# Splitting the down weights in four shared slots, with every low part subtracted on GpSimd

## What was changed

The three extra slots go; unit u of phase ph uses ring slot (u + 2 ph) mod 4, and later chunks are split into a slot shifted to match (`split_slot`). A unit's high part then waits for the unit four before it, or for one of the last four up chunks. The negated copies and the adding transfers go; GpSimd subtracts for all 14 units. The buffers of the sums, their order on VectorE and the waits follow, and one `give` at the end moves ahead of one `low_ple`.

```diff
-ADDED = (8, 10, 12)
-LOW_UNITS = N_UNITS - len(ADDED)
-SUM_AT = (0, 1, 0, 3, 1, 2, 0, 3, 2, 1)
+SUM_AT = (0, 1, 3, 0, 1, 2, 3, 0, 2, 1)
...
+def split_slot(c):
+    return (c + 2 * min((c - C_UP) // PH_CHUNKS, PHASES)) % RING if c >= C_UP else c % RING
...
-        def unit_slot(u):
-            i = u % 7
-            return (ehi[i], elo[i]) if i < 3 else (whi[i - 3], wlo[i - 3])
+        def unit_slot(ph, u):
+            i = (u + 2 * ph) % RING
+            return whi[i], wlo[i]
...
-            def unit_add(ph, u):
-                pool.wait_ge(d_neg, len(ADDED) * ph + ADDED.index(u) + 1)
-                pool.dma_start(unit_slot(u)[1][:, :], ws[SUM_AT[SUM_UNITS.index(u)]][:, :],
-                               accum_op=ALU.add).then_inc(x_low[u], 16)
...
                 for u in range(N_UNITS):
-                    if u in ADDED:
-                        unit_add(ph, u)
-                    else:
-                        unit_low(ph, u)
+                    unit_low(ph, u)
...
             def unit_high(ph, u):
-                if u >= 7:
-                    act.wait_ge(unit_done, N_UNITS * ph + u - 6)
-                elif u >= 3:
-                    act.wait_ge(chunk_done, C_UP + PH_CHUNKS * (ph + 1) - RING + u - 2)
-                elif ph:
-                    act.wait_ge(unit_done, N_UNITS * (ph - 1) + u + 8)
+                if u >= RING:
+                    act.wait_ge(unit_done, N_UNITS * ph + u - RING + 1)
+                else:
+                    act.wait_ge(chunk_done, C_UP + PH_CHUNKS * (ph + 1) - RING + u + 1)
...
-                if u in ADDED:
-                    act.wait_ge(d_hi, N_UNITS * ph + u + 1)
-                    nc.scalar.activation(low[:, :], high[:, :].bitcast(F32), ACT.Copy, scale=-1.0).then_inc(d_neg, 1)
...
                 if pair % PH_PAIRS == PH_PAIRS - 1:
-                    unit_high(pair // PH_PAIRS, 6)
+                    unit_high(pair // PH_PAIRS, 3)
...
-                if n in (3, 5):
-                    dve.wait_ge(act_lo, 2 * (PH_PAIRS * ph + (2 if n == 3 else 3)) + 1)
-                elif n in (2, 4, 6, 7, 8):
-                    dve.wait_ge(d_lo, lows_upto(ph, {2: 2, 4: 5, 6: 6, 7: 7, 8: 9}[n]))
-                elif n == 9:
-                    dve.wait_ge(x_low[8], 16 * (ph + 1))
+                if n in (2, 5):
+                    dve.wait_ge(act_lo, 2 * (PH_PAIRS * ph + (2 if n == 2 else 3)) + 1)
+                elif n >= 3:
+                    dve.wait_ge(d_lo, lows_upto(ph, {3: 2, 4: 5, 6: 6, 7: 7, 8: 9, 9: 8}[n]))
...
-                    if p >= 2:
-                        weight_sum(ph, 2 * p - 3)
+                    if p == 2:
+                        weight_sum(ph, 1)
...
                 low_sums(pair)
+                weight_sum(ph, 3)
                 weight_sum(ph, 4)
...
             low_ple(2)
+            give(PHASES - 1, 6)
             low_ple(3)
-            give(PHASES - 1, 6)
```

More of the change, by code:

```diff
@@ L163, in lows_upto @@
 def lows_upto(ph, u):
-    return LOW_UNITS * ph + u + 1 - sum(x < u for x in ADDED)
+    return N_UNITS * ph + u + 1
 def after_down(c):
@@ L228, in build @@
         alo = at("alo", [P, PH_PAIRS, 7, HALF], BIG + 28 * KB, F32R)
-        ehi = [at(f"ehi{i}", [P, CW], (152 + 4 * i) * KB, F32R) for i in range(3)]
-        elo = [at(f"elo{i}", [P, CW], (164 + 4 * i) * KB, F32R) for i in range(3)]
         held = [at(f"held{i}", [P, CW], (176 + 4 * i) * KB) for i in range(4)]
@@ L343, in build @@
         y_copy = sem("y_copy")
-        w_sum, d_hi, d_neg, d_lo, d_step = (sem(n) for n in ("w_sum", "d_hi", "d_neg", "d_lo", "d_step"))
-        x_low = {u: sem(f"x_low{u}") for u in ADDED}
+        w_sum, d_hi, d_lo, d_step = (sem(n) for n in ("w_sum", "d_hi", "d_lo", "d_step"))
         unit_done, res_moved = sem("unit_done"), sem("res_moved")
@@ L504, in lo_part @@
                 pool.wait_ge(w_hi, whole_count(c) if isinstance(c, int) else c - (RING - 1))
-                nc.gpsimd.tensor_tensor(wlo[s][:, 0:CW // 2], raw[s][:, 0:CW // 2], whi[s][:, 0:CW // 2].bitcast(F32), ALU.subtract)
-                nc.gpsimd.tensor_tensor(wlo[s][:, CW // 2:CW], raw[s][:, CW // 2:CW], whi[s][:, CW // 2:CW].bitcast(F32),
+                to = split_slot(c) if isinstance(c, int) else s
+                nc.gpsimd.tensor_tensor(wlo[to][:, 0:CW // 2], raw[s][:, 0:CW // 2], whi[to][:, 0:CW // 2].bitcast(F32), ALU.subtract)
+                nc.gpsimd.tensor_tensor(wlo[to][:, CW // 2:CW], raw[s][:, CW // 2:CW], whi[to][:, CW // 2:CW].bitcast(F32),
                                         ALU.subtract).then_inc(w_lo, 1)
@@ L552, in unit_low @@
                 o, q = UNITS[u]
-                high, low = unit_slot(u)
+                high, low = unit_slot(ph, u)
                 whole = source(PRODUCTS[o][1], q) if PRODUCTS[o][2] is None else ws[SUM_AT[SUM_UNITS.index(u)]]
@@ L590, in hi_part @@
                     act.wait_ge(unit_done, N_UNITS * (after_down(c) - 1) + 11 + s)
-                nc.scalar.activation(whi[s][:, :], raw[s][:, :], ACT.Copy).then_inc(w_hi, 1)
+                to = split_slot(c) if isinstance(c, int) else s
+                nc.scalar.activation(whi[to][:, :], raw[s][:, :], ACT.Copy).then_inc(w_hi, 1)
             def square_x(j):
@@ L832, in tap_up @@
                 if f >= 8 and f % 8 in (0, 2):
[L833 to L836, removed]
+                    act.wait_ge(d_lo, lows_upto(f // 8 - 1, 10 + f % 8))
                 nc.scalar.activation(ytile[f % 4], up_bank(f, 0), ACT.Identity, bias=0.0,
@@ L890, in square_ple @@
                     act.wait_ge(acc_ok, KD + m - 3)
[L891 to L894, removed]
+                elif m % 2 == 0:
+                    act.wait_ge(d_lo, lows_upto(PHASES - 1, 12 - m))
                 nc.scalar.activation(tmp[:, m % 4, :], h3[m][:, :], ACT.Square).then_inc(sqr, 1)
@@ L911, in _ @@
                         unit_high(ph, 0)
-                        unit_high(ph, 1)
                     elif pair:
@@ L916, in _ @@
                     if p == PH_PAIRS - 1:
-                        unit_high(ph, 2)
-                        unit_high(ph, 3)
+                        unit_high(ph, 1)
                     elif pair:
@@ L922, in _ @@
                     if p == PH_PAIRS - 1:
-                        unit_high(ph, 4)
-                        unit_high(ph, 5)
+                        unit_high(ph, 2)
                     elif pair:
@@ L930, in _ @@
                     act_pair(pair)
-                for u in range(7, N_UNITS):
+                for u in range(RING, N_UNITS):
                     unit_high(ph, u)
@@ L1351, in weight_sum @@
                 _, a, b, op = PRODUCTS[o]
-                if n in (3, 5):
-                    dve.wait_ge(act_lo, 2 * (PH_PAIRS * ph + (2 if n == 3 else 3)) + 1)
-                elif n in (2, 4, 6, 7, 8):
-                    dve.wait_ge(d_lo, lows_upto(ph, {2: 2, 4: 5, 6: 6, 7: 7, 8: 9}[n]))
-                elif n == 9:
-                    dve.wait_ge(x_low[8], 16 * (ph + 1))
-                elif ph and n == 0:
-                    dve.wait_ge(x_low[10], 16 * ph)
+                if n in (2, 5):
+                    dve.wait_ge(act_lo, 2 * (PH_PAIRS * ph + (2 if n == 2 else 3)) + 1)
+                elif n >= 3:
+                    dve.wait_ge(d_lo, lows_upto(ph, {3: 2, 4: 5, 6: 6, 7: 7, 8: 9, 9: 8}[n]))
                 elif ph:
-                    dve.wait_ge(d_lo, LOW_UNITS * ph)
+                    dve.wait_ge(d_lo, lows_upto(ph - 1, 11 if n == 0 else 13))
                 for block in (a, b):
@@ L1818, in up_pair @@
                             pe.wait_ge(d_step, GIVEN[6] * (ph - 1) + GIVEN[5 + p])
-                        channels(c, c % RING, mbank[4 * (p % 2) + 2 * t + half][:, :], uhi, ulo, 0, KD, True, True)
+                        channels(c, split_slot(c), mbank[4 * (p % 2) + 2 * t + half][:, :], uhi, ulo, 0, KD, True, True)
             def unit(ph, u):
@@ L1830, in unit @@
                     pe.wait_ge(d_step, GIVEN[6] * ph + GIVEN[o - 4])
[L1831 to L1834, removed]
+                pe.wait_ge(d_lo, lows_upto(ph, u))
                 for k in range(2):
@@ L1882, in _ @@
                         turn_back(m)
-                last = project(C_PP % RING, t, gbank[t][:, :], slice(0, T))
+                last = project(split_slot(C_PP), t, gbank[t][:, :], slice(0, T))
                 last.then_inc(pp_done if t < TT - 1 else chunk_done, 1)
@@ L1901, in _ @@
                     pe.wait_ge(h_ok, KD)
-                channels(C_PG + m, (C_PG + m) % RING, gbank[m][:, :], uhi, ulo, 0, KD, True, True,
+                channels(C_PG + m, split_slot(C_PG + m), gbank[m][:, :], uhi, ulo, 0, KD, True, True,
                          before={0: gate_first, 3: channel_sum_3}.get(m))
@@ L1906, in _ @@
                 pe.wait_ge(gate_ok, t + 1)
-                project(C_PQ % RING, t, gbank[t][:, :], slice(0, T)).then_inc(pp_done, 1)
+                project(split_slot(C_PQ), t, gbank[t][:, :], slice(0, T)).then_inc(pp_done, 1)
```

(4 more changed lines are left out.)

## The program it belongs to

```python
h = h + jnp.concatenate([y_lru, y_att], axis=-1) @ w_out[i]
u = rmsnorm(h, ln_ffn[i])
g_up, v_up = jnp.split(u @ w_up[i], 2, axis=-1)            # D_FF = 3072
g_up = causal_dwconv(g_up, ffn_conv_w[i], ffn_conv_b[i])   # 3 taps
h = h + (jax.nn.gelu(g_up) * v_up) @ w_down[i]
gate = jax.nn.sigmoid(rmsnorm(h, ln_ple[i]) @ w_ple_gate[i])
h = h + gate * (p[i].astype(h.dtype) @ w_ple_proj[i])
```

## Baseline

| | |
|---|---|
| time, median of 3 runs | 634.71 us (634.63 to 634.75) |
| profiled execution | 634.72 us, span 632.9 us |
| TensorE matmul busy | 628.2 us (99%), granted clock full in all slices |
| VectorE busy | 438.8 us (69%) |
| ScalarE busy | 337.3 us (53%) |
| GpSimd busy | 361.5 us (57%) |
| chain that ended last | PE 98%, DVE 1% |

### One profiled run, no edit

One profiled execution on the slowest core, in us unless ns is written; L12 is line 12 of the kernel. 1 busy time (PEld: TensorE's weight loads), 2 busy tenths in 40 slices (PEclk: granted clock), 3 DMA queues, 4 the chain that ended last, 5 costly groups with the idle time before them and its releaser, 6 DMA issues.

```text
span 632.9 us, 7947 instructions
## 1 busy us (share of the span) xinstructions
PE 628.2 (99%) x2885; PEld 521.8 (82%) x2885; DVE 438.8 (69%) x650; ACT 337.3 (53%) x492; POOL 361.5 (57%) x267
## 2 busy tenths in 40 slices
PE   9999999999999999999999999999999999999997
PEld 7887788888888888888888888888888888888886
DVE  3692499978748787769734467697354677988574
ACT  5779953878836455546333345453343364467341
POOL 6684433743307537499664455996635569963370
PEclk9999999999999999999999999999999999999999
DMA  8743225471103644204546222054462222653122
GB/s 307 279 135 99 100 99 142 116 201 66 35 1 127 240 169 164 99 1 104 129 142 240 84 100 100 1 124 130 146 232 86 98 84 102 168 164 99 34 84 83
DMA packets 22934, 77.80 MB, mean 123 GB/s; under 512 B 2672, under 2 KB 3184, under 8 KB 22640
## 3 DMA queue, kind: packets, MB, share of 16 engines
q1 hardware_dynamic: 21456, 72.45, 34.0%
q0 software_dynamic: 1296, 4.72, 4.0%
q10 hardware_dynamic: 144, 0.13, 0.1%
HBM read 64.83 MB, written 4.19 MB: 109 GB/s over the span
## 4 chain that ended last, share of the span: by engine, by line
PE 98%; DVE 1%; issue 0%; ACT 0%; POOL 0%; DVEq 0%; POOLq 0%
PE psum L1519 30%; PE psum L1521 29%; PE psum L1520 29%; PE psum L1715 2%; PE psum L1701 1%; PE psum L1661 1%; PE psum L1565 1%; PE psum L1568 1%; PE psum L1573 1%; PE psum L1598 1%; PE psum L1631 1%; DVE tok L1387 1%; PE psum L1616 1%; DVE ulo L1402 0%; PE psum L1848 0%; PE psum L1682 0%
## 5 line engine op out<-in xcount | busy, mean ns | idle before, releaser
L505 POOL TENSOR_TENSOR wlo<-raw,whi 128x512 fp32r<-128x512 f32 x82 | 112.7, 1375 | 193.4 <-ACT whi L591 193.0
L1520 PE MATMUL psum<-ulo,whi 128*128 128x512 f32 x488 | 190.0, 389 | 0.0
L1521 PE MATMUL psum<-uhi,wlo 128*128 128x512 f32 x488 | 190.0, 389 | 0.0
L1519 PE MATMUL psum<-uhi,whi 128*128 128x512 f32 x488 | 190.0, 389 | 0.0
L506 POOL TENSOR_TENSOR wlo<-raw,whi 128x512 fp32r<-128x512 f32 x82 | 117.2, 1429 | 0.0
L591 ACT ACTIVATE whi<-raw 128x1024 fp32r<-128x1024 f32 x78 | 81.9, 1054 | 58.0 <-PE psum L1521 57.3
L1521 PEld LDWEIGHTS psum<-uhi,wlo 128*128 128x128 f32 x488 | 91.6, 188 | 19.1
L1520 PEld LDWEIGHTS psum<-ulo,whi 128*128 128x128 f32 x488 | 91.6, 188 | 19.0
L1519 PEld LDWEIGHTS psum<-uhi,whi 128*128 128x128 f32 x488 | 91.6, 188 | 18.9
L837 ACT ACTIVATE tmp<-psum,vec 128x512 f32<-128x512 f32 x24 | 16.6, 690 | 84.3 <-DVE psum L1293 84.3
L1364 DVE TENSOR_TENSOR ws<-raw,held 128x1024 f32<-128x1024 f32 x24 | 47.1, 1988 | 9.3 <-POOL elo L557 9.1
(11 more groups left out here) (253 smaller groups left out, 1184.7 us busy)
## 6 DMA issues: line engine op xcount, KB each, us to landing
raw<-in_weights SPq DMA_DIRECT2D x94, 512.0 KB, 3.3
held<-in_weights SPq DMA_DIRECT2D x12, 512.0 KB, 5.6
wlo<-ws POOLq DMA_DIRECT2D x6, 512.0 KB, 5.8
xtok<-in_x SPq DMA_DIRECT2D x4, 512.0 KB, 9.2
out<-first SPq DMA_DIRECT2D x1, 2048.0 KB, 8.8
back<-out SPq DMA_DIRECT2D x1, 2048.0 KB, 8.0
first<-in_x_t SPq DMA_DIRECT2D x7, 256.0 KB, 7.2
raw<-in_weights SPq DMA_DIRECT2D x7, 256.0 KB, 7.3
```

What stands on the lines that cost most here:

```text
L505: nc.gpsimd.tensor_tensor(wlo[s][:, 0:CW // 2], raw[s][:, 0:CW // 2], whi[s][:, 0:CW // 2].bitcast(F32), ALU.subtract)
L1519: mm(o, ahi, bhi, start=start, stop=False, skip_group_check=shared)
L1520: mm(o, ahi, blo, start=False, stop=False, skip_group_check=shared)
L1521: return mm(o, alo, bhi, start=False, stop=stop, skip_group_check=shared)
```

## A guess before measuring

The prediction took TensorE to bound the kernel, with matmuls 628.2 of 632.9 us. Added waits in the three down stages, 6 + 6 + 3 = 15 us, took 634.7 us to a forecast of 649 us, range 638 to 661.

## Measured

The edit cost 2.9% of the run time.

The changed kernel takes 653.01 us (median of 4 runs, 652.19 to 653.64) against 634.67 us: a ratio of 1.0288, 95% interval 1.0276 to 1.0300, or 18.3 us more.

The account below looks back on a forecast made before the run.

Parts of the forecast that it names:

- The mechanism: Down stages: unit u is split only after unit u-4, sums slow GpSimd's 14 low parts, TensorE waits; slower, chance 0.89.
- The price of a sum: GpSimd in the down stages: about 1 us charged for each of about eight sums and activation splits.
- the eleven low parts from unit 3 on: GpSimd, middle down stage: 28.5 us of low parts plus about eight sums and splits at 1 us, ending at 449.
- unit 3's start: Middle down stage: unit 3's high part comes near 412.4 us, with unit 0 begun near 408.5.
- The wait per stage: Down stages: GpSimd done at 449 us, unit 13 due at 442.4, so TensorE waits 6 to 7 us per stage.
- The last phase: Last down stage: the sixteen transposes hide about 3 us of TensorE's wait, leaving 3 us.
- 6 + 6 + 3 = 15: TensorE's added waiting in us over the three down stages, the last with 3.
- The way to the other side: Down stages: sums rarely overlap GpSimd's work, its 2.6 us keep step, time stays 634.7 us; within 0.2% had chance 0.07.

## Review

### Why the prediction was right, and where its sum was off

**The mechanism held.** The forecast was 649 us in a range of 638 to 661, slower with a chance of 0.89; measured were 653.01 us. Its reason was that with four slots a unit's high part waits for the last up chunk or for the unit four before it, so that GpSimd starts late, that VectorE's weight sums stretch its subtractions, and that TensorE then waits for low parts in all three down stages. The trace shows just this: each stage of 14 units took 43.06 us instead of 38.08, or 45.64 instead of 39.87 in the last phase, and the up stages not a hundredth more.

**The main cause is the loss of the three extra slots, because GpSimd's low parts are slowed by the weight sums.** Each half of that sentence was tried alone, and neither alone lengthened a down stage by more than 0.03 us. With the seven slots kept and all 14 low parts on GpSimd the kernel took 635.84 us, 1.2 us more than before, and no down stage was longer. With the four slots kept but most of the sums cut to 8 of 1024 columns, the second down stage took 38.11 us, while the first, with whole sums in the same run, took 43.04. Four slots make the low part of unit 4 start 7.8 us into the stage instead of 1.4 us ahead of it; slow halves add 8 us to the subtractions of units 3 to 11 (18 halves in 30.9 us, where 18 at 1.25 us are 22.5). With seven slots the halves were as slow (units 4 to 13 took 33.7 us, with four slots 32.0); they only began earlier. The three down stages hold 15.7 of the 18.9 us between the profiled spans. Without the late start the lead pays for the slow halves, and without the slow halves 2.5 us a unit on GpSimd keeps ahead of 2.72 on TensorE.

**The work moved to GpSimd is not the cause by itself.** The run with seven slots and all 14 low parts shows that. Four slots with the three adding transfers put back, so with less subtraction on GpSimd, took 655.94 us. The transfers need the early start even more: unit 8's was issued 21.7 us into the stage, the moment TensorE wanted it. And in both runs with four slots and whole sums unit 7, ahead of all three added low parts, already began 2.7 us late. What those three add to the rest of the 5.0 us was not tried apart.

**The price of a sum was right.** The prediction charged GpSimd about 1 us for each of some eight sums and splits beside it and 36.5 us for the eleven low parts from unit 3 on; they took 35.9 us (415.48 to 451.41). Seven sums cost 6.9 us and VectorE's split of the product 1.5. Eleven times 1.31 + 1.30 are 28.7 us and not the 28.5 of the prediction, which changes nothing; at the trace's undisturbed pace, a half every 1.25 us, they are 27.5. It put unit 3's start 3.9 us into the stage, by an estimate that it doesn't work out; measured were 3.8.

**The wait per stage was put a little high,** at 6 to 7 us where 5.0 was measured, since the prediction took 2.6 us for a unit from busy time over the number of instructions. That count includes short transposes; a unit takes 2.72 us, which gives GpSimd 1.5 us more by the end of a stage. The worst moment is unit 11, 4.8 us late, not unit 13: once the sums are done GpSimd catches up.

**The last phase was the term that was mis-sized.** The prediction let the sixteen transposes between the last units hide half of the wait and charged 3 us. Nothing was hidden: that stage lost 5.8 us, and the stretch behind it, for which the prediction has no term, 3.6 more. VectorE, which had waited 4.93 and 1.42 us for low parts in that stage, came later with its additions of the last products, for reasons that were not isolated further; TensorE stood for 2.32 us before the remaining transposes and then ran them at a granted clock of 0.53, in 3.20 us instead of 1.72. So 6 + 6 + 3 = 15 became 5.0 + 5.0 + 9.4, less 0.5 us elsewhere: 18.9 us between the profiled spans. The sum is as near as it is partly by luck: 2 us too much in the first two stages stand against 6.4 too little in the last.

**The way to the other side** was that the sums rarely meet GpSimd's work and the time stays at 634.7 us. The run with most of the sums cut to 8 columns in the second and third phases shows what it would have been worth: their down stages return to 38.11 and 39.89 us.

### What to carry to other kernels

Slots that look spare in the average may hold the lead of a slower producer: before giving them up, follow the producer's start and end in one stage against the due times of the consumer, with its slowed durations and not its best ones. An engine that keeps pace by 2.5 against 2.72 us has, without a lead, no room for a neighbour that adds 1 us to every third operation. When the consumer is TensorE, a wait can also cost clock behind it, as the 2.32 us did here; it need not, as the next section shows.

### What the runs showed of the hardware

VectorE's sums and GpSimd's subtractions, both with two inputs in SBUF, take turns by whole instructions. In the run in which most sums write 8 of 1024 columns, these sums show it on VectorE's timeline:

```profile
418.19 1.25 DVE L1341 TENSOR_TENSOR ws<-raw,held 128x8 f32<-128x8 f32 x1
...
429.09 2.34 DVE L1364 TENSOR_TENSOR tok<-tok,psum 128x1024 f32<-128x1024 f32 x2
431.35 0.33 DVE L1341 TENSOR_TENSOR ws<-raw,held 128x8 f32<-128x8 f32 x1
431.61 2.34 DVE L1364 TENSOR_TENSOR tok<-tok,psum 128x1024 f32<-128x1024 f32 x2
```

The first ended at 419.44 us, when GpSimd's half of 2.54 us (from 416.88) ended; the second at 431.68, when the half from 430.36, of 1.30 us, did. So 8 columns cost 0.33 to 1.25 us, the rest of GpSimd's instruction. The additions into `tok`, with one input in PSUM, ran 1.17 us each beside GpSimd halves of 1.29 and 1.30 us, so neither was slowed. The Trainium skill, page "SBUF — State Buffer", section "Who interferes with whom", says that a VectorE instruction with two SBUF inputs contends with a GpSimd instruction that reads SBUF, that one with at most one SBUF input outside the two-port modes does not, and that the port pair they share is an exclusive lock. These rows agree in all three.

TensorE's granted clock stayed at 1.00 through the transposes after a wait of 1.4 us (seven slots, all low parts on GpSimd) and was 0.53 and 0.64 in them after waits of 2.32 and 2.19 us (the changed kernel, and the one with most sums cut to 8 columns). But the length of the wait does not decide alone. In the run with four slots and the transfers put back TensorE stood longer in the first down stage, and the granted clock of the matmuls behind it, from 321.76 to 324.00 us, stayed at 1.00:

```profile
321.76 0.47 PE L1510 MATMUL psum<-whi,ahi 128*128 128x512 f32 x1 [2.45 <-DVE tok L1377]
```

What else decides is not shown. Over the whole execution the changed kernel's four runs had a mean granted clock of 0.996, 0.997, 0.999 and 1.000 and took 653.52, 653.64, 652.50 and 652.19 us.
